# The mixer's input stage with PSUM operands, v laid out by positions, and another order of loads and units

### Which function is being tuned?

```python
def rglru_sgu_mixer(h, w_in, conv_w, conv_b, w_r, b_r, w_i, b_i, lam, ln_g, ln_b, w_s, b_s, w_out):
    z = h @ w_in                                  # (512, 1024) @ (1024, 2048)
    a_x, a_g, b_u, b_v = jnp.split(z, 4, axis=-1)
    a_x = causal_dwconv(a_x, conv_w, conv_b)      # four taps
    y_a = rg_lru(a_x, w_r, b_r, w_i, b_i, lam) * jax.nn.gelu(a_g)
    y_b = spatial_gating(jax.nn.gelu(b_u), jax.nn.gelu(b_v), ln_g, ln_b, w_s, b_s)
    return jnp.concatenate([y_a, y_b], axis=-1) @ w_out

def rg_lru(x, ...):      # r, i = sigmoid(block-diagonal projections of x)
    log_a = -LRU_C * r * softplus(-lam)
    a = exp(log_a)
    u = sqrt(-expm1(2 * log_a)) * (i * x)
    return scan h[t] = a[t] * h[t-1] + u[t]

def spatial_gating(u, v, ...):
    v = layer_norm(v, ln_g, ln_b)                 # over the 512 channels
    mixed = (masked 128x128 mix over positions, per group) + b_s
    return u * mixed

def reference(x, ...):
    x = x + rglru_sgu_mixer(rms_norm(x, ...), ...)
    x = x + conv_ffn(rms_norm(x, ...), ...)
    x = x + chunk_band_attention(rms_norm(x, ...), ...)
    x = x + conv_ffn(rms_norm(x, ...), ...)
    return rms_norm(x, norm_final)
```

### Which lines change?

At the start all eight tiles of x are loaded ahead of the second weight unit, which comes in two halves as the first does; ScalarE takes all high parts of x first and the squares after them, into PSUM. The parameters of the recurrence come by a queue of their own. The four-tap convolution builds up in PSUM, its first tap on ScalarE; its low parts move from VectorE to GpSimd, as do two of the low parts of v. Sigmoids, the exponentials of twice the rate (in place of a square on VectorE), roots and gelus are written to PSUM. v is computed with positions on partitions (the activations are the stationary operand), so its transposes go. Units run one by one in the order a_x, b_v (2), gates, b_v (2), b_u, a_g (2), the spatial weights, a_g (2), and the scans come ahead of the spatial products. Cut to its core:

```diff
...
 WARM_UP = 14
-U_AX, U_BV, U_GATES, U_BU, U_AG0, U_SGU, U_AG1 = 0, 4, 8, 9, 13, 14, 15
+FIRST_TILES = [(unit, k) for unit in range(2) for k in range(KT)]
+STAT_AT = 4
+U_AX, U_BU = 0, 9
+U_BV, U_GATES = [4, 5, 7, 8], 6
+U_AG, U_SGU = [13, 14, 16, 17], 15
 U_OUT = 18
 U_UP = [U_OUT + KT, 0]
...
-SIDE_BANKS = [6, 7, 3, 4]
+BV_BANKS = [3, 4, 6, 7]
+SQUARE_BANKS = [3, 4, 5, 6]
+DECAY_BANKS = [0, 2, 1, 5]
+ROOT_BANKS = [2, 5]
+AG_BANKS = [3, 5, 0, 1]
+SGU_BANKS = [4, 6, 7]
+OUT_AHEAD = 2
 UP_BANKS = [0, 1, 2, 5, 6, 7]
...
 Y_ORDER = [4, 5, 6, 7, 0, 1, 2, 3]
...
+            load_half(0, 0)
+            load_x(0)
+            load_half(0, 1)
             for m in range(1, KT):
-                sp.dma_start(x[:, m], x_in[:, m]).then_inc(x_in_sem[m], 16)
-                if m in (5, 7):
-                    load_unit(m // 2 - 1)
-            sp.dma_start(par[:, C_FFN:], params[:, C_FFN:]).then_inc(par_in, 16)
+                load_x(m)
+            load_half(1, 0)
+            load_half(1, 1)
+            load_unit(2)
+            sp.dma_start(par[:, C_FFN:C_LRU], params[:, C_FFN:C_LRU]).then_inc(par_in, 16)
             for c in range(3, RAW):
                 load_unit(c)
...
-            for c in range(RAW, 2 * RAW):
+            for c in range(RAW, 2 * RAW + 3):
                 load_unit(c)
...
+            def conv_lo(m):
+                pool.wait_ge(ax_hi, m + 1)
+                nc.gpsimd.tensor_tensor(mxl[:, m], axc[:, m], mxh[:, m], ALU.subtract).then_inc(ax_lo, 1)
...
+            split_lo(2)
+            nc.gpsimd.memset(maskt[:], MASKED).then_inc(maskt_done, 1)
+            for c in range(3, 6):
+                split_lo(c)
+            conv_lo(0)
+            split_lo(6)
+            for m in range(1, MT_A):
+                conv_lo(m)
+            for c in range(7, 13):
+                split_lo(c)
+            v_split_lo(0)
+            split_lo(13)
+            v_split_lo(1)
             pool.wait_ge(raw_in[U_SGU % RAW], 16 * (U_SGU // RAW + 1))
-            pool.wait_ge(w_lo, U_AG0)
...
+            split_lo(18)
+            y_split_lo(4)
+            y_split_lo(5)
+            split_lo(19)
+            y_split_lo(6)
+            y_split_lo(7)
+            split_lo(20)
...
+            other_half_hi(0)
+            preload(ACT.Sqrt, 1)
+            for m in range(1, KT):
+                first_hi(m)
+            half_hi_part(1)
+            other_half_hi(1)
+            split_hi(2)
+            for m in range(KT):
+                if m >= 5:
+                    act.wait_ge(x_acc, m - 3)
+                dst = bank[SQUARE_BANKS[(m - 1) % 4]] if m else acc
+                nc.scalar.activation(dst[:], x[:, m], ACT.Square).then_inc(x_sq, 1)
+            split_hi(3)
+            split_hi(4)
...
+            def conv_tap(m):
+                act.wait_ge(ax_scaled, m + 1)
+                nc.scalar.activation(bank[MIX_BANKS[m]][:], axp[:, m % 2, 3:3 + T], ACT.Identity,
+                                     scale=lru_par(m, 3), bias=lru_par(m, 4)).then_inc(ax_tap, 1)
...
+                        act.wait_ge(w_used, U_GATES + 1)
+                    ps = bank[MIX_BANKS[item % 4]][:]
+                    nc.scalar.activation(ps if g else rec[:, m], ps, ACT.Sigmoid,
+                                         bias=lru_par(m, 5 + g)).then_inc(gate_sig, 1)
...
+                if m >= 2:
+                    act.wait_ge(ix_done, m + 1)
+                nc.scalar.activation(bank[DECAY_BANKS[m]][:], rec[:, m], ACT.Exp, scale=lru_rate2[:, m:m + 1]
+                                     ).then_inc(decay2_done, 1)
...
+            split_hi(10)
+            preload(ACT.Gelu_apprx_tanh, 3)
+            for n in range(4):
...
+                nc.scalar.activation(ps, ps, ACT.Gelu_apprx_tanh, scale=rstd_col[:, n:n + 1]).then_inc(gelu_v, 1)
+            split_hi(11)
+            preload(ACT.Sqrt, 4)
...
+            for m in range(KT):
+                norm_lo(0, m)
+            for m in range(1, KT):
+                dve.wait_ge(x_sq, m + 1)
+                if m > 1:
+                    dve.wait_ge(x_acc, m)
+                tt(acc[:], acc[:], bank[SQUARE_BANKS[(m - 1) % 4]][:], ALU.add).then_inc(x_acc, 1 if m > 1 else 2)
+            statistics(0)
...
+            def conv_scale(m):
+                dve.wait_ge(w_used, U_AX + m + 1)
+                if m >= 2:
+                    dve.wait_ge(ax_conv, m - 1)
+                tt(axp[:, m % 2, A_CONV - 1:], bank[MIX_BANKS[m]][:], rstd[:], ALU.mult).then_inc(ax_scaled, 1)
+            def conv_taps(m):
+                ps, src = bank[MIX_BANKS[m]][:], axp[:, m % 2]
+                dve.wait_ge(ax_tap, m + 1)
+                link(stt(ps, src[:, 2:2 + T], lru_par(m, 2), ps, ALU.mult, ALU.add))
+                link(stt(ps, src[:, 1:1 + T], lru_par(m, 1), ps, ALU.mult, ALU.add))
+                stt(axc[:, m], src[:, 0:T], lru_par(m, 0), ps, ALU.mult, ALU.add).then_inc(ax_conv, 1)
+            conv_scale(0)
+            conv_scale(1)
+            conv_taps(0)
+            conv_scale(2)
+            conv_taps(1)
+            conv_scale(3)
+            conv_taps(2)
+            conv_taps(3)
...
+            def gated_input(m):
+                dve.wait_ge(gate_sig, 2 * m + 2)
+                tt(axc[:, m], axc[:, m], bank[MIX_BANKS[(2 * m + 1) % 4]][:], ALU.mult).then_inc(ix_done, 1)
...
             for m in range(MT_A):
-                scaled_out(U_BV + m, vg[:, m])
-            for m in range(MT_A):
-                dve.wait_ge(gate_sig, 2 * m + 2)
-                tt(axc[:, m], axc[:, m], expm[:, m], ALU.mult).then_inc(ix_done, 1)
+                dve.wait_ge(tanh_done, m + 1)
+                dve.wait_ge(decay2_done, m + 1)
+                stt(expm[:, m], bank[DECAY_BANKS[m]][:], 1.0, expm[:, m], ALU.add, ALU.mult).then_inc(expm_done, 1)
...
+            def scan_input(m):
+                dve.wait_ge(expm_root, m + 1)
+                tt(axc[:, m], bank[ROOT_BANKS[m % 2]][:], axc[:, m], ALU.mult).then_inc(u_done, 1)
+            def recurrence(m):
+                dve.wait_ge(decay_done, m + 1)
+                dve.wait_ge(u_done, m + 1)
+                link(nc.vector.tensor_tensor_scan(rec[:, m], decay[:, m], axc[:, m], 0.0, ALU.mult, ALU.add))
...
             dve.wait_ge(ln_in, 16 * 4)
             for n in range(4):
-                stt(vg[:, n], bank[SIDE_BANKS[n]][:], ln_mv[:, n, 0:1], lng[:], ALU.subtract, ALU.mult).then_inc(ln_norm, 1)
+                ps = bank[BV_BANKS[n]][:]
+                stt(ps, ps, ln_mv[:, n, 0:1], lng[:], ALU.subtract, ALU.mult).then_inc(ln_norm, 1)
                 dve.wait_ge(ln_norm, n + 1)
-                stt(vg[:, n], vg[:, n], ln_rstd[:, n:n + 1], lnb[:], ALU.mult, ALU.add).then_inc(ln_affine, 1)
...
-            def recurrence(m):
...
-            v_split_lo(2)
-            v_split_lo(3)
+                stt(vg[:, n], ps, ln_rstd[:, n:n + 1], lnb[:], ALU.mult, ALU.add).then_inc(ln_affine, 1)
+            def scale_in_place(unit, b, done):
+                dve.wait_ge(w_used, unit + 1)
+                tt(bank[b][:], bank[b][:], rstd[:], ALU.mult).then_inc(done, 1)
+            scale_in_place(U_BU, MIX_BANKS[0], bu_scaled)
+            scale_in_place(U_BU + 1, MIX_BANKS[1], bu_scaled)
             recurrence(0)
-            scaled_out(U_BU + 1, gu[:, 1])
-            scaled_out(U_BU + 2, gu[:, 2])
+            scale_in_place(U_BU + 2, MIX_BANKS[2], bu_scaled)
+            recurrence(1)
+            recurrence(2)
+            scale_in_place(U_BU + 3, MIX_BANKS[3], bu_scaled)
+            recurrence(3)
+            scale_in_place(U_AG[0], AG_BANKS[0], ag_scaled)
...
                 dve.wait_ge(gelu_g, m + 1)
-                tt(rec[:, m], rec[:, m], axp[:, 0:T], ALU.mult).then_inc(y_prod, 1)
+                tt(rec[:, m], rec[:, m], bank[AG_BANKS[m]][:], ALU.mult).then_inc(y_prod, 1)
...
                 dve.wait_ge(gelu_u, gp + 1)
-                tt(vg[:, gp], vg[:, gp], gu[:, gp], ALU.mult).then_inc(y_prod, 1)
-                if gp == 0:
-                    scaled_out(U_BU + 3, gu[:, 3])
...
             pe.wait_ge(const_done, 3)
             pe.wait_ge(ident_done, 1)
-            pe.wait_ge(first_lo, 1)
-            for k in range(KT):
+            for unit, k in FIRST_TILES:
+                if k == 0:
+                    pe.wait_ge(half_lo, unit + 1)
                 if k == FIRST // P:
-                    pe.wait_ge(w_lo, 1)
+                    pe.wait_ge(w_lo, unit + 1)
                 pe.wait_ge(x_lo, k + 1)
-                ins = tiles(bank[MIX_BANKS[0]][:], U_AX, [k], k == 0, k == KT - 1, (xh, xl))
-            ins.then_inc(w_used, 1)
-            whole(U_AX + 1, MIX_BANKS[1])
+                ins = tiles(bank[MIX_BANKS[unit]][:], unit, [k], k == 0, k == KT - 1, (xh, xl))
+                if k == KT - 1:
+                    ins.then_inc(w_used, 1)
+            pe.wait_ge(w_lo, U_AX + 3)
+            tiles(bank[MIX_BANKS[2]][:], U_AX + 2, range(STAT_AT), True, False, (xh, xl))
             statistics(0)
```

(144 more changed lines are left out.)

291 lines of the change are left out of this document (125 added, 166 removed).

### What did one profiled run look like?

One profiled execution on the slowest core, in us unless ns is written; L12 is line 12 of the kernel. 1 busy time (PEld: TensorE's weight loads), 2 busy tenths in 40 slices (PEclk: granted clock), 3 DMA queues, 4 the chain that ended last, 5 costly groups with the idle time before them and its releaser, 6 DMA issues.

```text
span 1138.7 us, 15551 instructions
## 1 busy us (share of the span) xinstructions
PE 1108.9 (97%) x5215; PEld 922.4 (81%) x5215; DVE 685.9 (60%) x1081; ACT 430.3 (38%) x658; POOL 535.6 (47%) x411
## 2 busy tenths in 40 slices
PE   6999799999999999999999999999999999999996
PEld 4888688888888888888788888888888888888885
DVE  7969775766666652223777776675766666651113
ACT  5294244322223232332556555544232222333321
POOL 4447764544444445554332333264444444455552
PEclk8999899999999999999999999999999999999998
DMA  8282222322232223332322222132332223223302
GB/s 276 79 262 77 74 95 90 110 94 92 92 103 99 92 93 111 111 111 93 109 95 93 85 82 93 37 111 84 103 108 93 92 92 103 99 93 111 110 19 74
DMA packets 37588, 115.08 MB, mean 101 GB/s; under 512 B 4752, under 2 KB 7440, under 8 KB 37552
## 3 DMA queue, kind: packets, MB, share of 16 engines
q1 hardware_dynamic: 35376, 110.41, 29.3%
q10 hardware_dynamic: 2176, 4.19, 1.1%
HBM read 112.19 MB, written 6.59 MB: 104 GB/s over the span
## 4 chain that ended last, share of the span: by engine, by line
PE 34%; issue 31%; POOL 21%; DVE 2%; POOLq 0%; ACT 0%; DVEq 0%; ACTq 0%
POOL wl L346 12%; PE bank L1096 11%; PE bank L1097 11%; PE bank L1098 11%; POOL wl L345 10%; DVE rec L847 1%; DVE x L1089 0%; DVE rec L862 0%; DVE expm L846 0%; POOLq L343 0%; DVE axp L788 0%; PE bank L1281 0%; PE bank L1282 0%; PE bank L1328 0%; POOL yl L374 0%
## 5 line engine op out<-in xcount | busy, mean ns | idle before, releaser
L345 POOL TENSOR_TENSOR wl<-raw,wh 128x512 fp32r<-128x512 f32 x191 | 252.4, 1321 | 573.0 <-ACT wh L424 573.0
L1096 PE MATMUL bank<-xh,wh 128*128 128x512 f32 x1008 | 396.7, 394 | 7.8 <-DVE xl L722 7.8
L1098 PE MATMUL bank<-xh,wl 128*128 128x512 f32 x1008 | 393.4, 390 | 0.0
L1097 PE MATMUL bank<-xl,wh 128*128 128x512 f32 x1008 | 393.4, 390 | 0.0
L424 ACT ACTIVATE wh<-raw 128x1024 fp32r<-128x1024 f32 x191 | 202.2, 1060 | 359.7 <-PE bank L1098 317.2
L346 POOL TENSOR_TENSOR wl<-raw,wh 128x512 fp32r<-128x512 f32 x191 | 266.7, 1397 | 0.0
L1096 PEld LDWEIGHTS bank<-xh,wh 128*128 128x128 f32 x1008 | 189.9, 188 | 50.0 <-DVE xl L722 7.4
L1098 PEld LDWEIGHTS bank<-xh,wl 128*128 128x128 f32 x1008 | 189.7, 188 | 39.7
L1097 PEld LDWEIGHTS bank<-xl,wh 128*128 128x128 f32 x1008 | 189.9, 188 | 38.2
L1096 PE MATMUL bank<-ah,wh 128*128 128x512 f32 (+1 forms) x357 | 134.6, 377 | 0.0
L1097 PE MATMUL bank<-al,wh 128*128 128x512 f32 (+1 forms) x357 | 134.4, 377 | 0.0
(11 more groups left out here) (196 smaller groups left out, 1123.0 us busy)
## 6 DMA issues: line engine op xcount, KB each, us to landing
raw<-weights SPq DMA_DIRECT2D x191, 512.0 KB, 3.3
bias_scratch<-ext_scratch SPq DMA_DIRECT2D x1, 4096.0 KB, 19.1
bias<-bias_scratch ACTq DMA_DIRECT2D x8, 512.0 KB, 3.6
x<-x_in SPq DMA_DIRECT2D x8, 256.0 KB, 5.4
out<-x SPq DMA_DIRECT2D x4, 384.0 KB, 3.0
raw<-weights SPq DMA_DIRECT2D x2, 256.0 KB, 3.4
out<-x SPq DMA_DIRECT2D x2, 256.0 KB, 2.2
lng<-ln_g SPq DMA_DIRECT2D x1, 256.0 KB, 9.9
```

Of the source, the lines that this page charges most:

```text
L345: nc.gpsimd.tensor_tensor(low[:, 0:FIRST], raw[:, c % RAW, 0:FIRST], high[:, 0:FIRST], ALU.subtract)
L1096: nc.tensor.matmul(dst, w_hi_part, m_hi, start=first, stop=False)
L1097: nc.tensor.matmul(dst, w_hi_part, m_lo, start=False, stop=False)
L1098: return nc.tensor.matmul(dst, w_lo_part, m_hi, start=False, stop=last)
```

### How long did it take before?

| | before |
|---|---|
| time, median of 3 | 1139.53 us (1139.44 to 1141.24) |
| span of the profiled execution | 1138.7 us |
| PE busy | 1108.9 us (97%) |
| DVE busy | 685.9 us (60%) |
| ACT busy | 430.3 us (38%) |
| POOL busy | 535.6 us (47%) |
| mean granted TensorE clock | 0.988 |
| HBM traffic | 112.19 MB read, 6.59 MB written |

### Did it help?

Change in run time: -0.41%.

The kernel before took 1139.44 us (median of 5, 1138.29 to 1141.24), the changed one 1134.91 us (1134.37 to 1135.92). The ratio is 0.9959, with a 95% interval of 0.9948 to 0.9970. The profiled execution has a span of 1133.1 us, against 1138.7.

What follows compares the result with a forecast made beforehand. The prediction took TensorE's stream of matmuls to bound the kernel, with two holes in the mixer. Its terms, 5 + 10 + 1.5 - 3 = 13.5 us, gave 1126 us, with 1118 to 1133 eight times in ten.

Steps and rivals of the forecast that it cites:

- Two holes in TensorE's stream: Mixer, 10 to 25 us and 120 to 140 us: TensorE leaves full pace, losing 8 us and 10.9 us.
- The start: Mixer, 10 to 25 us: x ahead of unit 1 and squares moved away win 5 of the 8 us.
- The tail: Mixer, 120 to 140 us: operands in PSUM and earlier scans win 10 of the 10.9 us.
- Transposes gone: Mixer: sixteen transposes go, about 1.5 us won by estimate.
- New waits: Mixer: GpSimd's six more splits, gates waiting for its low parts and ScalarE's table loads cost 3 us.
- The sum for the mixer: Mixer: 5 + 10 + 1.5 - 3 = 13.5 us won.
- The later blocks are untouched: Blocks behind the mixer: untouched and TensorE-bound, so the 13.5 us gain should last to the end.
- The strongest counter-case: Gates and units' splits: GpSimd and ScalarE hold TensorE 3 to 5 us each, clock falls, about 1144 us; slower 0.05.

### Why was the prediction right about the mixer's sum and wrong about the time?

The main cause of the measured outcome: the rebuilt mixer gains 13.5 us by the first tile of its output projection, and 8.4 us of that are given back later, because the change widened a table of small values by 40 bytes and so moved the buffers behind it by 32 bytes against the weights. With that shift, matmuls with these buffers as moving operand (the 512 columns that stream past the 128x128 weights) are 0.2333 us apart in place of 0.2267. The kernel before with the wider table alone took 1148.0 us in place of 1140.2. The changed kernel padded so that the shift is 256 or 512 bytes took 1127.4 and 1127.0 us, where the kernel before took 1138.6: a gain of 11 to 12 us, in place of 4.5.

- *Two holes in TensorE's stream, 8 us at the start and 10.9 us at the tail, bound the mixer.* Right. The change closed both: from 10 to 25 us there are 31 more matmuls of 512 columns (7.0 us at 0.2266 us each) and 8 of one column (1 us), and from 120 to 140 us 48 more (10.9 us). Two readings on the way were off: the full pace is 0.2266 us and not 0.217, as a stretch also counts the matmuls that began before it, and VectorE was 98% busy only from 120 to 130 us (43% from 130 to 140).
- *The start: 5 us of the 8 won, by x ahead of the second weight unit and squares out of the way.* Undersized, and half of the reason fell. All 8 us were won. With two tiles of x loaded behind that unit again only 3 of the 39 matmuls were missing by 25 us, and the time didn't change (1135.3 us against 1136.2, both with the table padded). What held the kernel before was the order of the work behind the loads: ScalarE put the copy of the second unit and a square ahead of the high part of x's tile 6, and VectorE an addition of squares ahead of the low part of tile 7, so that this low part was done at 19.7 us although its high part was ready at 15.0. In the changed kernel all low parts of x are done at 13.9 us. None of these steps was undone alone, so their shares stay open. The gain is not the same in every execution: in one of the seven profiled ones of changed kernels (the one with a shift of 256 bytes) only 57 matmuls ran from 10 to 25 us in place of 68 to 72, with 3.5 us of waits for low parts of x and a clock of 0.83 from 10 to 20 us.
- *The tail: 10 of the 10.9 us won, since VectorE's products with an operand in PSUM take 0.69 us in place of 1.59 us and the scans come earlier.* Right: there is no wait of TensorE from 110 us to the end of the mixer in the profile after, and the lead grows from 2.6 us at the last matmul ahead of the output projection (120.4 against 117.8 us) to 13.5 us at its first tile. What the two operands alone cost was misread, though: in the kernel before a product of two SBUF operands took 0.69 us as well, four times from 68 to 72 us, while GpSimd rested:

```profile
L817 DVE TENSOR_TENSOR axc<-axc,expm 128x512 f32<-128x512 f32 x4 | 2.8, 692 | 5.4 <-ACT expm L497 5.4
```

  The 1.59 us are those of products that ran beside GpSimd. In the changed kernel the four products of the scans with the gelus have an operand in PSUM and took 0.69 us each, three of them wholly beside GpSimd.
- *Transposes gone, about 1.5 us.* Right: in the kernel before the sixteen held TensorE from 70.44 to 72.10 us, 1.7 us.
- *New waits cost 3 us.* Undersized; they cost about 7.5 us. From 40 to 60 us 18 matmuls are missing (4.1 us). From 90 to 100 us there is a wait of 2.1 us for GpSimd's low part of the spatial weights, and then 256-column matmuls mostly 0.21 us apart in place of 0.12 us at a reduced clock: 18 of them take 3.4 us in place of 2.2. The first has its cause in seventeen instructions of 128x4 elements for the rate of the recurrence, which VectorE runs between the convolution and the gated input, while GpSimd subtracts. The timeline after, VectorE and below it GpSimd (start us, us):

```profile
40.88 1.31 DVE L878 TENSOR_SCALAR small<-small 128x4 f32<-128x4 f32 x1
42.23 0.18 DVE L879 RECIPROCAL small<-small 128x4 f32<-128x4 f32 x1
42.44 1.00 DVE L880 TENSOR_TENSOR small<-small 128x4 f32<-128x4 f32 x1
43.48 1.22 DVE L881 TENSOR_TENSOR small<-small 128x4 f32<-128x4 f32 x1
...
49.31 1.28 DVE L928 TENSOR_TENSOR axc<-axc,bank 128x512 f32<-128x512 f32 x2
...
40.87 3.81 POOL L388 TENSOR_TENSOR mxl<-axc,mxh 128x512 fp32r<-128x512 f32 x3
```

  With the seventeen moved ahead of the convolution, where GpSimd rests, the last of the four (L881) took 0.17 us at 27.81 us, and all seventeen 3.4 us in place of 8.5. GpSimd's three subtractions end about every 1.27 us, at 42.1, 43.4 and 44.7 us, and the three slow instructions shown end at 42.2, 43.4 and 44.7: each lasts until a subtraction is over. The reciprocal between them took 0.18 us all the same, so it is not every instruction that is held. The Trainium skill (GPSIMD Engine Reference, 1. Specifications) says that GpSimd shares its SBUF interfaces with VectorE and contends with instructions that have two SBUF inputs or use a two-port mode; the trace agrees, 1.22 us against 0.17 us. Moving these instructions to VectorE's idle time took that wait away, but only 1.8 us off the time (1128.3 us against 1130.1, with overlapping intervals): TensorE then stood 1.0 us at 42 us and 2.95 us at 90 us for low parts that GpSimd had not finished, in place of 1.65 us.
- *The sum for the mixer, 13.5 us.* It came out as 13.5 us by luck, because two wrong terms cancelled: 3 us too little for the start and about 4.5 us too little for the waits. The terms as measured add up to 13.1 us; the last 0.4 us are not attributed. And 13.5 us is one execution: with the shift mended the lead at the same place was 14.9 us in one profiled execution and 11.4 us in another.
- *"The later blocks are untouched and TensorE-bound, so the gain should last to the end."* This is the step that failed. Their code is untouched, and TensorE-bound they are, but the buffers that their matmuls read were moved. The down projections went from 355 to 345 matmuls in 80 us, without a wait and at full clock, and the lead shrank from 13.5 to 5.1 us. The full diff had the line, `[P, 62]` to `[P, 72]`, ahead of all the buffers concerned.

The strongest counter-case of the prediction, waits of 3 to 5 us each with a fallen clock up to 1144 us, was half right in kind: two such waits came, at 50 and 94 us, both with a lower granted clock behind them (0.83 in those stretches), but they were paid from the mixer's gain, which still met its sum. What took the time from there to 1134.9 us is the 8.4 us lost behind the mixer's first output tile; without them this sum gives 1126.5 us, and with the shift mended 1127.0 and 1127.4 us were measured. Waits of the 3 us that the prediction took off would have brought the time into the range too, at about 1130.4 us, but then the mixer would have gained more than its sum.

### What carries over to other kernels?

Where a kernel is bound by TensorE, compare the count of matmuls in equal stretches before and after in every stage, the untouched ones first: a stage that is 100% busy at full clock can still have changed its pace. Before costing a change by its logic, look whether it changes the size of any buffer that is allocated ahead of others, and keep the distances between moving and stationary buffers where they were, or move them by a multiple of 256 bytes, which cost nothing here. And when seventeen tiny instructions are moved, check who else uses SBUF at their new place.

### What did the runs show of the hardware?

The spacing of these matmuls (128x128 stationary and 512 columns moving, four bytes each, full clock) depends on the distance in a partition between the buffers of the moving and of the stationary operand. The table has the down projections of a feed-forward block from 420 to 500 us; the shift is that of the moving buffers `ah` and `al` (high and low parts of the block's middle) against the weights, from a distance of 35328 bytes between `ah` and the weights' high parts. The times are from several chips, on which the kernel before took 1138.6 to 1140.2 us.

| shift, bytes | matmuls in 80 us | kernel |
|---|---|---|
| 0 | 355 | before, 1139.4 us |
| 0 (all moved by 32) | 355 | before, 1139.8 us |
| 32 | 344 | before, 1148.0 us |
| 32 | 345 | after, 1134.9 us |
| 64 | 351 | after, 1130.1 us |
| 128 | 345 | after, 1136.2 us |
| 256 | 355 | after, 1127.4 us |
| 512 | 354 | after, 1127.0 us |

The runs fit a period of 256 bytes, with 64 bytes as the least bad of the shifts inside it; shifts between 64 and 256 other than 128 were not tried, nor which of the reads gives way inside the chip. Moving the weights and all buffers behind them by 32 bytes against x did the same to the stages that read x (345 in 80 us, and 1156.7 us in all), and nothing to the down projections (355). For the spacing itself the Trainium skill (TensorE: Matmul & The Clock Gate, Back-to-back issue gap) gives 512/2.4 + 2.5, 216 ns, for an isolated matmul of 512 columns, says that in a stream the load of the stationary operand counts as well, and has about 131 ns for such a stream; here, with a new stationary operand for each matmul, the best measured spacing is 0.2266 us and the worst 0.2333 us, and the measurement decides.
